# SyncE waits for the first chunk of w_in before it issues the other chunks, and issues the S5 table behind chunk one

**Trace summary.** One profiled execution on the slowest core, in us unless ns is written; L12 is line 12 of the kernel. 1 busy time (PEld: TensorE's weight loads), 2 busy tenths in 40 slices (PEclk: granted clock), 3 DMA queues, 4 the chain that ended last, 5 costly groups with the idle time before them and its releaser, 6 DMA issues.

```text
span 339.0 us, 3715 instructions; the slowest of 8 cores (329.6 to 339.0 us)
## 1 busy us (share of the span) xinstructions
PE 225.1 (66%) x1369; PEld 94.2 (28%) x1369; DVE 196.8 (58%) x470; ACT 76.7 (23%) x162; POOL 157.2 (46%) x154
## 2 busy tenths in 40 slices
PE   0999996999987710246684655785566564665874
PEld 0344675789834300001140101141101010110111
DVE  0698822999821777995533795535696533445401
ACT  3591665319651120110010110010110000000101
POOL 7000000001300288788777758777647877763100
PEclk9999998997899965555587555578555555557597
DMA  7998433668563099999999999999999999999921
GB/s 148 315 342 255 161 104 148 247 251 263 236 247 95 0 268 312 321 330 324 335 307 334 332 334 327 340 343 338 307 333 326 337 333 319 330 335 330 349 83 33
DMA packets 23537, 91.31 MB, mean 269 GB/s; under 512 B 2656, under 2 KB 2912, under 8 KB 22368
## 3 DMA queue, kind: packets, MB, share of 16 engines
q0 software_dynamic: 18432, 67.12, 59.5%
q1 hardware_dynamic: 5008, 23.83, 21.0%
q10 hardware_dynamic: 80, 0.13, 0.1%
HBM read 90.81 MB, written 0.26 MB: 269 GB/s over the span
## 4 chain that ended last, share of the span: by engine, by line
DMA 32%; PE 30%; POOL 20%; issue 8%; DVE 7%; ACT 1%; SPq 0%; DVEq 0%; POOLq 0%; ACTq 0%
DMA reg_c<-v_tab_in,eid 19%; POOL reg_c L389 12%; DMA reg_c<-u_tab_in,eid 11%; PE PS L610 9%; POOL reg_c L396 8%; PE PS L860 3%; PE PS L716 2%; PE PS L698 2%; PE PS L768 2%; PE PS L726 2%; DMA reg_a<-winu_in 2%; PE PS L658 2%; PE PS L645 1%; PE PS L815 1%; PE PS L702 1%
## 5 line engine op out<-in xcount | busy, mean ns | idle before, releaser
L860 PE MATMUL PS<-reg_c,reg_b 128*64 128x512 f32 x256 | 110.7, 974 | 86.9 <-DMA reg_c<-v_tab_in,eid 86.8
L1194 DVE SCALAR_TENSOR_TENSOR reg_c<-reg_c,xn 128x1024 f32<-128x1024 f32 x64 | 77.7, 1225 | 74.9 <-DMA reg_c<-u_tab_in,eid 74.8
L389 POOL DMA_INDIRECT reg_c<-u_tab_in,eid x64 | 76.1, 1189 | 55.1 <-DVE eid L1127 36.5
L396 POOL DMA_INDIRECT reg_c<-v_tab_in,eid x64 | 70.8, 1106 | 27.1 <-issue 15.5
L860 PEld LDWEIGHTS PS<-reg_c,reg_b 128*64 128x64 f32 x256 | 19.0, 190 | 174.7 <-DMA reg_c<-v_tab_in,eid 112.9
L376 POOL TENSOR_TENSOR reg_a<-hc,vec 128x1984 f32<-128x1984 f32 x1 | 4.1, 4093 | 76.5 <-DVE reg_a L1050 76.5
L610 PE MATMUL PS<-reg_a 128*128 128x512 f32 x64 | 30.8, 631 | 8.1 <-DMA reg_a<-winu_in 8.1
L548 ACT ACTIVATE gact<-dots 128x4 f32<-128x4 f32 x16 | 3.3, 204 | 119.0 <-DVEq L1229 119.0
L610 PEld LDWEIGHTS PS<-reg_a 128*128 128x128 f32 x64 | 12.4, 203 | 22.8 <-issue 22.1
L815 PE MATMUL PS<-reg_a,x2T 128*64 128x256 f32 x96 | 14.3, 463 | 0.0
L533 ACT ACTIVATE q_sb<-PS,ss 128x256 f32<-128x256 f32 x4 | 1.9, 470 | 43.5 <-PE PS L815 43.5
(11 more groups left out here) (263 smaller groups left out, 283.7 us busy)
## 6 DMA issues: line engine op xcount, KB each, us to landing
reg_a<-wq_in SPq DMA_DIRECT2D x3, 2048.0 KB, 8.7
reg_a<-winc_in SPq DMA_DIRECT2D x2, 2048.0 KB, 12.7
reg_b<-wout_in SPq DMA_DIRECT2D x2, 2048.0 KB, 9.4
reg_a<-xw_in SPq DMA_DIRECT2D x8, 256.0 KB, 6.2
reg_a<-winu_in SPq DMA_DIRECT2D x8, 256.0 KB, 7.3
reg_c<-wq_in SPq DMA_DIRECT2D x2, 1024.0 KB, 6.9
reg_c<-u_tab_in,eid POOLq DMA_INDIRECT x64, 20.6
reg_c<-v_tab_in,eid POOLq DMA_INDIRECT x64, 21.1
```

Of the source, the lines that this page charges most:

```text
L389: pool.indirect_dma_start(uring[:, s, :], None, u_tab, bass.IndirectOffsetOnAxis(ap=eid[:, hp, k:k + 1], axis=0)).then_inc(u_full[s], 16)
L396: pool.indirect_dma_start(vring[:, s, :], None, v_tab, bass.IndirectOffsetOnAxis(ap=eid[:, hp, k:k + 1], axis=0)).then_inc(v_full[s], 16)
L860: mm = pe.matmul(PS[h * OWN:(h + 1) * OWN, 4, :], v_lhs[:, b % LHS_SLOTS, n % BATCH, :], vring[:, s, h * BANK:(h + 1) * BANK], start=False ...
L1194: ins = stt(uring[:, s, :], uring[:, s, :], 1.0, xn[:], ALU.mult, ALU.mult, accum_out=dots[:, hp, k:k + 1])
```

**Timings so far.**

| what | value |
|---|---|
| median of 3 runs | 339.54 us (339.36 to 342.07) |
| the profiled execution's own time | 340.8 us |
| span of its slowest core (core 2) | 339.0 us |
| spans of the eight cores | 335.8, 334.9, 339.0, 329.6, 335.9, 331.5, 336.3, 332.1 us |
| TensorE busy | 225.1 us (66%) |
| VectorE busy | 196.8 us (58%) |
| ScalarE busy | 76.7 us (23%) |
| GpSimd busy | 157.2 us (46%) |

**Computes.**

```python
h = rmsnorm(x, norm1_g)                       # x: (1, 512, 1024) float32
z = h @ w_in                                  # (1024, 1536): S5 512 | conv value 512 | conv gate 512
y_ssm  = s5_mixer(z[..., :512], lam_re, lam_im, log_dt, ssm_b_re, ssm_b_im, ...)   # 32 groups, 64 states
y_conv = conformer_conv(z[..., 512:1024], z[..., 1024:], ...)
x = x + concatenate([y_ssm, y_conv]) @ w_out
x = x + peer_ffn(rmsnorm(x, norm2_g), ...)    # 8 heads x 16 of 16384 experts, rows of two tables gathered
return rmsnorm(x, final_g)

# inside s5_mixer, what the "S5 table" (lam_re, lam_im, log_dt, B) is needed for:
dt = exp(log_dt); mag = exp(lr * dt); ang = li * dt
lb_re, lb_im = mag * cos(ang), mag * sin(ang)  # and their powers
```

**Modification.** SyncE waits on `w0_in`, the semaphore of the first `winu` chunk, right after it has issued chunk 0; only then does it issue chunk 1, the S5 table (which stood behind chunk 0 until now), and chunks 2 to 7. Nothing else differs.

```diff
@@ block.sync
             for k in range(NC):
                 if k == 0:
                     sp.dma_start(vec[:], vecs).then_inc(vec_in, 16)
                 sp.dma_start(xw[:, k, :], xw_d[:, k, :]).then_inc(chunk_in[k], 16)
                 sp.dma_start(winu[:, k, :], winu_d[:, k, :]).then_inc(chunk_in[k] if k else w0_in, 16)
                 if k == 0:
+                    sp.wait_ge(w0_in, 16)
+                if k == 1:
                     sp.dma_start(prm, ssm).then_inc(prm_in, 16)
```

**Predicted.** The prediction took TensorE's chain to bound the kernel, chunk 2 waiting for the S5 table through ScalarE. The 2.5 us gained on chunk 0 is all absorbed, the later table adds 2 us: 341.4 us, range 339.0 to 343.6.

**Effect.** Run time went up by 1.7%.

| kernel | median | ratio to the kernel before |
|---|---|---|
| before | 340.81 us (339.36 to 343.96, 4 runs) | |
| changed | 346.64 us (344.29 to 350.44, 4 runs) | 1.0167, 95% interval 1.0119 to 1.0215 |

The change makes the kernel slower by 1.7%, about 5.7 us.

A forecast was written before the change was run, and what follows sets the result against it.

The forecast's parts named there:

- Chunk 0 earlier, gain absorbed: TensorE's start: first winu chunk lands near 5.4 us, TensorE starts about 2.5 us earlier, all lost again at chunk 2.
- Chunk 2 starts 7.9 us behind the table: ScalarE scales chunk 2 only behind two Sin needing the S5 table, so its scaling ends 7.9 us after the landing.
- The table lands near 11 us: S5 table load, issued near 6.5 us behind 512 KB of chunk 1: lands 2 us later than on core 2.
- slip by the same amount: VectorE's power tables, which hang on the S5 table, become late by the same 2 us as chunk 2.

**Why the prediction was right in its mechanism and wrong in its size.**

The prediction was 341.4 us, 1.9 us more than before, with a range up to 343.6; the changed kernel took 346.64 us beside 340.81. It lies outside, and slower by over 1% had been given a chance of only 0.25. Two steps failed: the delay of the S5 table was put at 2 us and was 3.5 us on average, and the slower clock behind the pause, 1.5 us on average, was not in the sum at all.

**The main cause.** ScalarE runs its program in order, and in it chunk 1's scaling stands behind the first use of the S5 table and chunk 2's behind the two Sin computed from it. The change delays the table (first use 12.14 us on average against 8.60), so TensorE, which needs the scaled chunks, stands idle for 2.57 and 3.36 us on the slowest core. With the changed loads kept and only those two scalings moved ahead of the table's waits, the ratio to the kernel before fell from 1.0167 (1.0119 to 1.0215) to 1.0015 (0.9967 to 1.0064). The changed kernel measured once more gave 1.0102 (1.0027 to 1.0178), whose interval overlaps the last one; the traces part them: TensorE's first square sums, right behind chunk 3, stood at 28.69 and 28.21 us on average in the two traces of the changed kernel and at 25.34 with the scalings moved. The same move on the kernel before gave 0.9987 (0.9942 to 1.0033), so it is no gain of its own.

**Chunk 0 earlier, gain absorbed: right.** The prediction had TensorE start near 5.4 us, about 2.5 us earlier. It started at 5.86 us on average against 7.23, 1.4 us earlier, and nothing of it reached chunk 2.

**Chunk 2 starts 7.9 us behind the table: right.** The trace after gives 21.70 - 13.76 = 7.94 us on the slowest core and 7.94 to 7.96 us on all eight.

**The table lands near 11 us: the term that was mis-sized.** The estimate had the table issued near 6.5 us, which held (6.53 on average), and divided the 792 KB of chunk 1 and the table by 200 to 250 GB/s. Measured, the table was first used 5.6 us after its issue instead of 4.5, at 12.14 us on average, and at 13.76 on the slowest core, so there this step alone was short by 2.8 us. The windows of that core (window, its length, busy us of PE, PEld, DVE, ACT and POOL, granted clock, DMA share, GB/s) show where they went:

```profile
5.00:6.00 1.00, 0.00 (x0) 0.00 (x0) 0.00 (x0) 0.49 (x1) 1.00 (x1) 1.00 0.21 78
6.00:7.00 1.00, 0.71 (x1) 0.50 (x2) 0.00 (x0) 0.75 (x2) 1.00 (x1) 1.00 0.00 0
7.00:8.00 1.00, 1.00 (x2) 0.34 (x1) 0.00 (x0) 0.00 (x0) 0.17 (x1) 1.00 0.82 141
8.00:9.00 1.00, 1.00 (x2) 0.34 (x1) 0.00 (x0) 0.00 (x0) 0.00 (x0) 1.00 0.91 184
9.00:10.00 1.00, 1.00 (x3) 0.47 (x2) 0.00 (x0) 0.00 (x0) 0.00 (x0) 1.00 0.86 111
10.00:11.00 1.00, 1.00 (x3) 0.39 (x2) 0.00 (x0) 0.00 (x0) 0.00 (x0) 1.00 0.74 142
11.00:12.00 1.00, 1.00 (x3) 0.19 (x1) 0.00 (x0) 0.00 (x0) 0.00 (x0) 1.00 0.89 288
...
5.60:5.80 0.20, 0.00 (x0) 0.00 (x0) 0.00 (x0) 0.20 (x1) 0.20 (x1) 1.00 0.03 10
5.80:6.00 0.20, 0.00 (x0) 0.00 (x0) 0.00 (x0) 0.20 (x1) 0.20 (x1) 1.00 0.00 0
7.00:7.20 0.20, 0.20 (x1) 0.00 (x0) 0.00 (x0) 0.00 (x0) 0.17 (x1) 1.00 1.12 92
```

Three things are in them. First, nothing moves from 5.80 to 7.00 us. SyncE issued chunk 1 at 6.11 us, so 0.3 us of this lie between the last bytes of chunk 0 and the issue, and 0.9 us behind it. The Trainium skill, "DMA: Bandwidth & Descriptors", "Anatomy of one DMA — SWDGE (gpsimd) path", puts a fixed 2 us on each transfer that GpSimd issues, most of it the receipt behind the last byte. SyncE issues these loads, and the trace differs: 1.2 us in all, the larger part ahead of the first byte. Second, this core moved 145 GB/s on average from 7 to 11 us. Cores 3 and 4 did as little (144 and 142), the other five 202 to 232, so that the mean of the eight was 193 GB/s, close to the 200 that they had moved from 2 to 7 us in the kernel before. Why three cores got less, no run isolates. Third, the windows of core 7 add up to 866 KB by 12.00 us, more than the 792 KB of the estimate, and the table was used only at 13.76. Chunk 2, issued right behind the table at 7.43 us, shares these bytes, or the table's signal came long after its last byte; no run tells the two apart.

The prediction also took core 2 as its measure. On that core these values came near the forecast: TensorE started at 5.36 us, the table was used at 10.76 and chunk 2 started at 18.71, against 5.4, 11 and 19, and the clock did not fall. But the kernel's time is that of the slowest core, where the table came 1.6 us later than on average, and which core is slowest changes: core 2 had the longest span before, 339.0 us, and 333.6 after.

**The clock: a term that was missing.** The prediction counted the pause and not what follows it. On six of eight cores the products of chunks 2 and 3 took 8.61 to 10.04 us instead of 7.13, (1.48 + 1.70 + 2.91 + 1.67 + 1.70 + 2.90) / 8 = 1.5 us on average, at a granted clock of 0.50. In the repeat of the changed kernel it was again six cores, with 8.61 to 10.18 us. The Trainium skill, "TensorE: Matmul & The Clock Gate", Part 1, says that a gate sets the clock by how busy TensorE has recently been. The trace agrees: with most of the pause filled by surplus products, the sixteen matmul records of chunks 2 and 3 took at most 7.13 us on all cores again. That the kernel as a whole gets this time back was not shown: the filled version measured 1.0111 (1.0 to 1.0221) times the kernel before.

**The sum.** At chunk 3's end the average core had lost 5.0 us: 3.5 us from the table's delay (12.14 - 8.60) and 1.5 us from the clock. At the first gather it was 5.4 us, at the end about 5.7. In the repeat it was 4.5 us at chunk 3's end, 3.9 at the first gather (117.97 - 114.10) and 1.0% at the end. The prediction had 2 us for the table and nothing for the clock.

**VectorE's powers "slip by the same amount": true and without effect.** The kernel before with the table first used at 11.87 us, but chunks 1 and 2 scaled ahead of it, took 0.9987 times the time before.

**The two halves of the change.** The table behind chunk 1 without any wait gave 1.0108 (1.0065 to 1.015). The wait with the table directly behind it gave 1.0044 (0.9995 to 1.0092): the table lost only 0.5 us, but chunk 1 then landed late. At chunk 3's end the average core had lost 2.5 us in the first and 1.9 us in the second; which half weighs more is not shown, as the intervals overlap. Even where neither scaling waited for the table, chunk 2 of one core landed at 16.09 us and held TensorE for 2.98 us, and on average the square sums stayed 1.6 us late; that is what the changed loads cost without the table's hold on ScalarE.

**What to carry to other kernels.**

Before a small load is moved behind a large one, follow who stands behind it in the program order of the engine that uses it: here 280 KB of table held up two scalings that had nothing to do with it. The distance from the table to the scaled chunk 2 was 7.9 us on six of eight cores before the change (8.2 and 8.3 where chunk 1 landed late) and 7.9 us on all eight after it, so the whole question is the landing. That is to be sized core by core, here 9.68 to 14.01 us, with the loads that are issued right behind it in mind, and not by one core. Where a change opens an idle stretch of 2 to 3.4 us on TensorE, add the slower matmuls that may follow to the sum.

**What the hardware showed that was not expected.**

- A pause of 3.36 us on TensorE was followed by a granted clock of 0.50 on six of eight cores and cost up to 2.9 us (3.1 in the repeat), nearly as much as the pause. The length of the pause did not decide it. With the wait alone, pauses of 2.02 and 2.41 us were followed by a fall (8.83 and 8.69 us for the sixteen records of chunks 2 and 3). With the new order on ScalarE a pause of 2.98 us was not (7.27 us), nor was one of 3.38 us on one core with the table behind chunk 1 and no wait (7.13 us).
- Moved to the front of the loads that follow the wait, the 280 KB table was used 3.1 us after its issue (9.09 - 6.02, mean of eight cores). Behind 512 KB of chunk 1 it took 5.6 us (12.14 - 6.53), and without the wait, in front of chunk 1 but behind chunk 0, 6.5 us (8.60 - 2.12).
